# Rotary chunk ahead of the up projections, and the norm's sums behind the adds, in a two-layer mixing stage

## What was changed

The rotary tiles 4 and 5 get the first chunk of query weights, and so come ahead of tiles 0 to 3 (the host packs the weights in that order); the banks and the counts that others wait for follow. VectorE makes the rotation right after the gates' scaling, in a scratch tile of its own, and diagonals 6 and 7 right behind the root and the lows of tiles 2 and 3, no longer during attention; ScalarE evicts tiles 6 to 9 together behind diagonals 4 and 5. The branch steps beside attention start one step earlier. In the tail VectorE does adds and low halves first and all eight sums last, and ScalarE all eight high halves ahead of the squares.

```diff
-    PARTS_AT = {s: 2 if s < 16 else 3 for s in range(6, 20)}
-    U_LOW = (1, 2, 3, 4, 5, 8, 6, 7, 9, 10, 11, 12, 13, 14)
+    PARTS_AT = {s: 3 if 16 <= s < 18 else 2 for s in range(5, 20)}
+    U_PLACE = (3, 4, 5, 6, 1, 2, 7, 8, 9, 10, 11, 12, 13, 14)
...
-        return bank[i % 4] if i < 6 else bank[(i - 4) % 4] if i < 10 else bank[(5, 6, 7, 4)[i - 10]]
+        return bank[(2, 3, 0, 1, 0, 1, 2, 3, 0, 1)[i]] if i < 10 else bank[(5, 6, 7, 4)[i - 10]]
...
 mix2_pe:
-        for i in range(2):
+        for i in (4, 5):
...
         values(0)
-        for i in range(2, 6):
+        for i in range(4):
...
-            if i >= 4:
-                pe.wait_ge(u_lo.sem, u_lo(l, U_LOW[i - 4]))
+            if i >= 2:
+                pe.wait_ge(u_hi.sem, u_hi(l, U_PLACE[i + 2]))
             mm = column_tile(pe, ch, u_bank(i)[:, :], 3, lambda k: cq_hi[:, k, :], lambda k: cq_lo[:, k, :], first=3 * (i % 2))
...
-            if i == 4:
+            if i == 2:
                 pe.wait_ge(branch_y.sem, branch_y(l, 2 * MH))
                 pe.wait_ge(bs_sq.sem, bs_sq(l, 4))
...
         for i in range(6, 10):
-            if i < 8:
-                pe.wait_ge(u_lo.sem, u_lo(l, U_LOW[i - 4]))
-            else:
-                pe.wait_ge(u_hi.sem, u_hi(l, i - 3))
+            pe.wait_ge(u_lo.sem, u_lo(l, U_PLACE[i - 6]))
...
-            for k, at in ((4, 1), (5, 1), (6, 3), (7, 4)):
+            for k, at in ((4, 0), (5, 0), (6, 2), (7, 3)):
                 if s == at:
                     branch_spread(k)
 mix2_act:
-        u_high(0)
-        u_high(1)
+        u_high(4)
+        u_high(5)
         for h in range(MH):
             branch_out(h, 4, MH)
-        u_high(2)
         act.wait_ge(cknorm.lo.sem, cknorm.lo(l, 2))
         act.wait_ge(branch_y.sem, branch_y(l, 2 * MH))
         for k in range(4):
             act.activation(probs[:, k, :], branch_tile(4 + k), ACT.Square).then_inc(bs_sq.sem, 1)
-        for i in range(3, 8):
+        for i in range(4):
             u_high(i)
         act.wait_ge(root_s.sem, root_s(l, 3 * ROOT_STEPS))
         for k in (4, 5):
...
             last.then_inc(bs_dg.sem, 1)
-        u_high(8)
-        u_high(9)
+        for i in range(6, 10):
+            u_high(i)
 mix2_dve:
-        u_low(0)
-        u_low(1)
         for k in range(4):
             v.wait_ge(zr_ev.sem, zr_ev(l, 6 + k))
             v.tensor_tensor(gates[:, k, :], gates[:, k, :], zrows[:, :], ALU.mult).then_inc(z_ev.sem, 1)
+        q_rope(0)
+        q_rope(1)
+        u_low(0)
+        u_low(1)
+        v.wait_ge(bs_tot.sem, bs_tot(l, 1))
+        root_on_dve(v, 32, bank[4][:, 0:32], 64, l, 2)
         u_low(2)
         u_low(3)
-        v.wait_ge(bs_tot.sem, bs_tot(l, 1))
-        root_on_dve(v, 32, bank[4][:, 0:32], 64, l, 2)
-        q_rope(0)
-        u_low(6)
-        u_low(7)
-        q_rope(1)
-        for i in range(8, 14):
+        branch_diagonals(6)
+        branch_diagonals(7)
+        for i in range(6, 14):
             u_low(i)
...
-        add_tiles(v, add_mix, ffn3norm, l,
-                  lambda k: plain_low(v, ffn3norm, l, lambda d: p2[:, l, FN0 + d:FN0 + d + 1], k))
+        for d in range(KD):
+            add_mix(d)
+            if d >= 1:
+                plain_low(v, ffn3norm, l, lambda k: p2[:, l, FN0 + k:FN0 + k + 1], d - 1)
+        plain_low(v, ffn3norm, l, lambda k: p2[:, l, FN0 + k:FN0 + k + 1], KD - 1)
+        norm_dve_sum(v, ffn3norm, l)
...
-    def plain_act(act, n, l, gain, ready):
-
-        for k in range(KD):
-            ready(act, k)
-            act.activation(hh[:, k, :], x[:, k, :], ACT.Copy, scale=gain(k)).then_inc(n.hi.sem, 1)
+    def plain_act(act, n, l, gain, ready, behind=0):
+
+        for k in range(KD + behind):
+            if k < KD:
+                ready(act, k)
+                act.activation(hh[:, k, :], x[:, k, :], ACT.Copy, scale=gain(k)).then_inc(n.hi.sem, 1)
+            if k < behind:
+                continue
+            k -= behind
             act.wait_ge(n.sum.sem, n.sum(l, max(k - 1, 0)))
             act.activation(sq[:, k % 2, :], x[:, k, :], ACT.Square).then_inc(n.sq.sem, 1)
         norm_act_root(act, n, l)
```

More of the change, by code:

```diff
@@ L323, in program @@
     qn_hi = place("qn_hi", [MH, S], F32R, at=hh_at)
-    qn_lo = place("qn_lo", [MH, S], F32R, at=hh_at + MH * S * 4)
+    qr_hi_at, qr_lo_at = hh_at + MH * S * 4, hh_at + (MH + 2) * S * 4
     mpt_hi = [place(f"mprobsT_hi{e}", [T, S], F32R, at=(region, branch_at)[e]) for e in range(2)]
@@ L327, in program @@
     branch_dg = place("branch_diagonals", [4, 8, P])
[L328 to L331, removed]
+    qn_lo = place("qn_lo", [MH, S], F32R)
+    qr_hi = place("qr_hi", [2, S], F32R, at=qr_hi_at)
+    qr_lo = place("qr_lo", [2, S], F32R, at=qr_lo_at)
     qr_swap = place("qr_swap", [2, S], at=qr_hi_at)
@@ L870, in plain_act, with ffn_act @@
         norm_act_root(act, n, l)
-    def ffn_act(act, f, l, gain, ready, conv):
-        plain_act(act, f.norm, l, gain, ready)
+    def ffn_act(act, f, l, gain, ready, conv, behind=0):
+        plain_act(act, f.norm, l, gain, ready, behind)
         with act.Fori(0, KF // 2) as i:
@@ L1754, in u_chunk @@
     def u_chunk(l, i):
-        return mix2_chunk(l, U_CHUNK + (0, 0, 1, 1, 2, 2, 3, 3, 3, 3, 4, 4, 4, 4)[i])
+        return mix2_chunk(l, U_CHUNK + (1, 1, 2, 2, 0, 0, 3, 3, 3, 3, 4, 4, 4, 4)[i])
     def u_bank(i):
-        return bank[i % 4] if i < 6 else bank[(i - 4) % 4] if i < 10 else bank[(5, 6, 7, 4)[i - 10]]
+        return bank[(2, 3, 0, 1, 0, 1, 2, 3, 0, 1)[i]] if i < 10 else bank[(5, 6, 7, 4)[i - 10]]
     def u_parts(i):
@@ L1907, in mix2_pe @@
         landed(pe, ch)
-        for i in range(2):
+        for i in (4, 5):
             for k in range(3):
-                b = (3 * i + k) * P
+                b = (3 * (i - 4) + k) * P
                 mm = mm3(pe, u_bank(i)[:, :], wh[:, ch.slot, b:b + P], wl[:, ch.slot, b:b + P], cq_hi[:, k, :], cq_lo[:, k, :],
                          k == 0, k == 2)
-                if i == 1 and k == 2:
+                if i == 5 and k == 2:
                     mm.then_inc(Ring.done, 1)
-                beside(72 + 3 * i + k)
+                beside(72 + 3 * (i - 4) + k)
         pe.wait_ge(far_at.sem, far_at(l, 2))
         values(0)
-        for i in range(2, 6):
+        for i in range(4):
             ch = u_chunk(l, i)
@@ L1936, in branch_spread @@
         def branch_spread(k):
-            pe.wait_ge(bs_dg.sem, bs_dg(l, k - 3))
+            pe.wait_ge(bs_dg.sem, bs_dg(l, 4))
             pe.wait_ge(u_lo.sem, u_lo(l, 14))
@@ L2162, in u_high @@
             if i in (4, 5):
-                act.wait_ge(u_hi.sem, u_hi(l, i + 1))
+                act.wait_ge(u_hi.sem, u_hi(l, U_PLACE[i]))
                 swap_halves(act, qr_swap[:, i - 4, :], qr_raw[:, i - 4, :], 32, qrswap_s[i - 4].sem)
@@ L2206, in beside_attention @@
         def beside_attention(s):
-            for k, at in ((4, 2), (5, 3), (6, 5), (7, 5)):
+            for k, at in ((4, 1), (5, 2), (6, 3), (7, 4)):
                 if s == at:
@@ L2379, in u_low @@
             hi, lo = u_parts(i)
-            v.wait_ge(u_hi.sem, u_hi(l, i + 1))
+            v.wait_ge(u_hi.sem, u_hi(l, U_PLACE[i]))
             if i < 4:
@@ L2391, in q_rope @@
             if e == 1:
-                v.wait_ge(u_lo.sem, u_lo(l, U_LOW[4]))
-            v.tensor_tensor(sq[:, 0, :], qr_raw[:, e, :], mcos[:, :], ALU.mult).then_inc(qrrope.sem, 1)
-            v.tensor_tensor(sq[:, 1, :], qr_swap[:, e, :], msin[:, :], ALU.mult).then_inc(qrrope.sem, 1)
+                v.wait_ge(u_lo.sem, u_lo(l, U_PLACE[4]))
+            v.tensor_tensor(rt[:, 0, :], qr_raw[:, e, :], mcos[:, :], ALU.mult).then_inc(qrrope.sem, 1)
+            v.tensor_tensor(rt[:, 1, :], qr_swap[:, e, :], msin[:, :], ALU.mult).then_inc(qrrope.sem, 1)
             v.wait_ge(qrrope.sem, qrrope(l, done + 2))
-            v.tensor_tensor(sq[:, 0, :], sq[:, 0, :], sq[:, 1, :], ALU.add).then_inc(qrrope.sem, 1)
+            v.tensor_tensor(rt[:, 0, :], rt[:, 0, :], rt[:, 1, :], ALU.add).then_inc(qrrope.sem, 1)
             v.wait_ge(qrrope.sem, qrrope(l, done + 3))
-            v.tensor_scalar(hi, sq[:, 0, :], 1.0, None, ALU.mult).then_inc(qrrope.sem, 1)
+            v.tensor_scalar(hi, rt[:, 0, :], 1.0, None, ALU.mult).then_inc(qrrope.sem, 1)
             v.wait_ge(qrrope.sem, qrrope(l, done + 4))
-            v.tensor_tensor(lo, sq[:, 0, :], f32(hi), ALU.subtract).then_inc(u_lo.sem, 1)
+            v.tensor_tensor(lo, rt[:, 0, :], f32(hi), ALU.subtract).then_inc(u_lo.sem, 1)
         def branch_diagonals(k):
@@ L2465, in ahead_of @@
         def ahead_of(s):
[L2466 to L2469, removed]
+            for k, at in ((4, 1), (5, 2), (6, 3), (7, 4)):
                 if s == at:
                     branch_scale(k)
-            for k, at in ((4, 4), (5, 4), (6, 6), (7, 6)):
+            for k, at in ((4, 3), (5, 3), (6, 5), (7, 5)):
                 if s == at:
@@ L2587, in _ @@
                 mix2_act(act, l)
```

(4 more changed lines are left out.)

## What the kernel has to compute

```python
def second_block(x, ...):
    for l in range(DEPTH):                       # DEPTH = 2
        h = rmsnorm(x, attn_norm[l])
        z = h @ w_in[l]
        (c_q, c_kv, k_rope, g_q, g_k, g_v, g_lr, g_g, r_q, r_k, r_v, r_g) = jnp.split(z, split_points, axis=-1)
        y_a = mla_branch(c_q, c_kv, k_rope, mla_q_norm[l], mla_w_uq[l], mla_kv_norm[l], mla_w_ukv[l], ...)
        y_a = head_rmsnorm(y_a, mla_out_norm[l]).reshape(B, S, 4 * 128)
        y_b = gla_branch(g_q, g_k, g_v, g_lr, g_g, ...)
        y_c = retention_branch(r_q, r_k, r_v, r_g, ...)
        x = x + jnp.concatenate([y_a, y_b, y_c], axis=-1) @ w_out[l]
        h = rmsnorm(x, ffn_norm[l])
        u = h @ ffn_w_up[l]
        a, bv = u[..., :D_FF], u[..., D_FF:]
        a = causal_dwconv_2(a, ffn_conv_w[l], ffn_conv_b[l])
        x = x + (jax.nn.silu(a) * bv) @ ffn_w_down[l]
    return rmsnorm(x, final_norm)

def mla_branch(c_q, c_kv, k_rope, q_norm, w_uq, kv_norm, w_ukv, cos, sin):
    q = (rmsnorm(c_q, q_norm) @ w_uq).reshape(B, S, 4, 128 + 64)         # the up projections
    q_nope, q_rope = q[..., :128], apply_rope_2(q[..., 128:], cos, sin)
    kv = (rmsnorm(c_kv, kv_norm) @ w_ukv).reshape(B, S, 4, 128 + 128)
    k_nope, v = kv[..., :128], kv[..., 128:]
    k_r = apply_rope_2(k_rope[:, :, None, :], cos, sin)[:, :, 0, :]
    return mla_attention(q_nope, q_rope, k_nope, k_r, v)                 # causal softmax attention
```

## Where the time went without the edit

| | |
|---|---|
| median of 3 runs | 3785.07 us (3781.32 to 3787.12) |
| the profiled execution | 3785.83 us, span in the trace 3784.0 us |
| TensorE matmul busy | 3582.2 us (95%) |
| VectorE busy | 2052.9 us (54%) |
| ScalarE busy | 1012.5 us (27%) |
| GpSimd busy | 1927.8 us (51%) |
| mean granted TensorE clock | 0.975 |
| chain that ended last | PE 64%, DVE 20%, issue 8%, ACT 6% |

### One profiled run, no edit

The page is one execution under the profiler, slowest core; times in us unless marked ns, Lnnn a source line. Parts: engine busy times, 40 slices in busy tenths (PEclk is TensorE's granted clock), DMA queues, the critical chain, the costliest instruction groups (busy, mean ns, idle before and its releaser), DMA issues.

```text
span 3784.0 us, 44359 instructions
## 1 busy us (share of the span) xinstructions
PE 3582.2 (95%) x16768; PEld 2922.7 (77%) x16768; DVE 2052.9 (54%) x3091; ACT 1012.5 (27%) x1699; POOL 1927.8 (51%) x1177
## 2 busy tenths in 40 slices
PE   6999998989999999998999999898899999889998
PEld 5888776878888888876787888677788787778877
DVE  5552597636542554289645552266656437665641
ACT  2110146232110111035523110144323204432320
POOL 4666451436666666652253666522366662236664
PEclk9999998999999999998999999998999999899999
DMA  3333381313333333346141333353123235312322
GB/s 115 96 98 97 90 186 45 118 55 95 97 96 99 95 100 94 96 128 143 40 139 51 95 100 94 102 125 85 45 89 99 87 120 127 84 45 89 99 87 88
DMA packets 106829, 362.57 MB, mean 96 GB/s; under 512 B 14320, under 2 KB 14992, under 8 KB 106128
## 3 DMA queue, kind: packets, MB, share of 16 engines
q1 hardware_dynamic: 91792, 319.54, 27.5%
q0 software_dynamic: 8640, 31.46, 4.5%
q10 hardware_dynamic: 6208, 8.92, 0.9%
HBM read 317.40 MB, written 2.10 MB: 84 GB/s over the span
## 4 chain that ended last, share of the span: by engine, by line
PE 64%; DVE 20%; issue 8%; ACT 6%; DMA 1%; POOL 0%; DVEq 0%; ACTq 0%; SPq 0%; POOLq 0%
PE banks L555 21%; PE banks L556 20%; PE banks L557 20%; DVE diagonals L911 4%; DVE squares L915 1%; DVE bias L1571 1%; DVE conv_acc L1596 1%; DVE square_sum L675 1%; DVE diagonals L1596 1%; DVE best L1567 1%; ACT diagonals L880 1%; PE banks L1842 1%; DVE scaled L919 1%; DVE diagonals L907 1%; DMA w_raw<-mid 1%
## 5 line engine op out<-in xcount | busy, mean ns | idle before, releaser
L591 POOL CAST w_hi<-w_raw 128x1024 fp32r<-128x1024 f32 (+1 forms) x540 | 564.8, 1046 | 1480.7 <-PE banks L557 1367.2
L596 POOL TENSOR_TENSOR w_lo<-w_raw,w_hi 128x1024 fp32r<-128x1024 f32 (+1 forms) x508 | 1232.6, 2426 | 40.7
L555 PE MATMUL banks<-h_hi,w_hi 128*128 128x512 f32 x2928 | 1160.5, 396 | 51.9 <-DVE x L2503 19.4
L556 PE MATMUL banks<-h_lo,w_hi 128*128 128x512 f32 x2928 | 1146.7, 392 | 0.0
L557 PE MATMUL banks<-h_hi,w_lo 128*128 128x512 f32 x2928 | 1146.2, 391 | 0.0
L555 PEld LDWEIGHTS banks<-h_hi,w_hi 128*128 128x128 f32 x2928 | 554.0, 189 | 187.9 <-issue 33.7
L557 PEld LDWEIGHTS banks<-h_hi,w_lo 128*128 128x128 f32 x2928 | 553.9, 189 | 117.1
L556 PEld LDWEIGHTS banks<-h_lo,w_hi 128*128 128x128 f32 x2928 | 554.6, 189 | 111.7
L555 PE MATMUL banks<-act_hi,w_hi 128*128 128x512 f32 x1056 | 412.3, 390 | 8.5 <-DVE act_lo L921 8.5
L557 PE MATMUL banks<-act_hi,w_lo 128*128 128x512 f32 x1056 | 411.8, 390 | 0.0
L556 PE MATMUL banks<-act_lo,w_hi 128*128 128x512 f32 x1056 | 411.7, 390 | 0.0
(11 more groups left out here) (396 smaller groups left out, 4458.7 us busy)
## 6 DMA issues: line engine op xcount, KB each, us to landing
w_raw<-gu SPq DMA_DIRECT2D x176, 512.0 KB, 3.5
w_raw<-mid SPq DMA_DIRECT2D x120, 512.0 KB, 3.6
w_raw<-up SPq DMA_DIRECT2D x88, 512.0 KB, 3.5
w_raw<-dn SPq DMA_DIRECT2D x96, 448.0 KB, 3.3
w_raw<-mix SPq DMA_DIRECT2D x62, 512.0 KB, 3.5
w_lo<-w_raw POOLq DMA_DIRECT2D x50, 512.0 KB, 5.0
w_raw<-dn SPq DMA_DIRECT2D x48, 512.0 KB, 3.5
w_raw_third<-mid SPq DMA_DIRECT2D x10, 512.0 KB, 5.8
```

Of the source, the lines that this page charges most:

```text
L555: pe.matmul(out, w_hi, m_hi, start=start, stop=False, skip_group_check=True)
L556: pe.matmul(out, w_hi, m_lo, start=False, stop=False, skip_group_check=True)
L591: g.tensor_copy(wh[:, ch.slot, 0:width], raw_tile(ch, width)).then_inc(Ring.hi[ch.slot], 1)
L596: eng.tensor_tensor(wl[:, ch.slot, 0:width], raw_tile(ch, width), f32(wh[:, ch.slot, 0:width]), ALU.subtract).then_inc(Ring.split[ch.slot], 1)
```

## A guess before measuring

TensorE was taken to bound the kernel, at 95% of the span. About 6.5 us in front plus 9.5 us in the tail made 16 us a layer, 32 us for two: 3753 us, range 3742 to 3769.

## On the chip

The kernel needs nearly the same time, 0.42% less.

| | before | after |
|---|---|---|
| median of 5 runs | 3785.07 us (3781.32 to 3791.39) | 3770.94 us (3762.25 to 3774.19) |
| ratio | | 0.9958, 95% interval 0.9946 to 0.9971 |
| the profiled execution | 3785.83 us, span 3784.0 us | 3762.25 us, span 3760.4 us |
| TensorE matmul busy | 3582.2 us | 3573.7 us |
| mean granted clock | 0.975 | 0.98 |

The change takes 14 us off, where 32 were forecast, and the time lies 2 us above the forecast range.

What follows compares the result with a forecast made beforehand.

Steps and rivals of the forecast that it cites:

- the front: Ahead of attention: second rotary chain leaves the key lows' way, removing most of a 7.3 us wait; net 5 to 8 us a layer.
- the tail: Ahead of the FFN: adds and lows first, sums last, removing a 9.7 us wait; net 7 to 11 us a layer.
- The branch totals: Beside attention: rotary swap issues ahead of the branch evictions on ScalarE may delay these totals by 1 us.
- The first half of the step: Tail: the seventh residual add lands with TensorE's last product, so the 9.7 us wait goes nearly whole.
- The second half: Tail: eight sums need 6 to 15 us against some 11 us of FFN products; 0 to 4 us return as wait.
- A tile of one add and one low half: Tail: with adds and lows alone, each tile needs about 1.6 us.
- The slow clock: Behind the wait ahead of the FFN: about 2 us of slow clock goes along with the 9.7 us wait.
- The forecast's way to a slower kernel: Sums take 23 us, totals no earlier, keys hold scores as long: about 3790 us; chance 0.02 of slower by over 0.2%.

## Looking back

### Why the prediction was right about the front and wrong about the tail

The main cause of the measured 14 us is the front, that is the rotary queries first and their rotation out of the key low halves' way: with the old tail put back, the kernel took 3770.63 us against 3770.94 us for the whole change and 3785.04 us before. The new tail (adds and low halves first, all eight sums last) by itself took 3782.16 us, a ratio of 0.9995 with an interval that holds 1.

**The front, forecast at 6.5 us a layer: right in its mechanism, and near in size.** It gave 14.4 us in two layers (interval 8 to 19). The step was that the second rotary chain moves into time in which VectorE waits and the last key low lands about when TensorE ends the value products. In the trace after, it lands 1.2 us behind them in the second layer (3267.06 against 3265.83), and the scores wait 1.3 us for it in one layer and not at all in the other, against 7.3 us in each before. The front was run only as a whole, so which of its moves carries how much is not shown.

The size agrees in part by luck. From the first up projection to the last head product TensorE stood idle for 9.8 to 10.2 us a layer in the traces with the old front and for 4.1 to 6.7 us in those with the new one, which is 3 to 6 us of the 7.2 us a layer. The rest is mainly the granted clock of that passage (0.92 to 0.94 with the old front, 0.95 to 0.99 with the new one), and that differs between executions of the same code.

Smaller points missed:

- The branch totals were to come 1 us later behind the rotary swap issues; in fact their 0.8 us wait went.
- A wait came that was not forecast, 1.5 and 3.4 us: the branch spread now stands one step earlier in attention and needs all value lows. In the second layer the half clock came with it: 0.50 for 5.4 us from its start at 3269.60.
- The sixteen diagonals ahead of the key lows took 7.82 us in the second layer and 4.08 us in the first, where before they took 3.3 us (eight in 1.65 us, eight in 1.64 us). The longest took 2.49 us, the median 0.28 us, and GpSimd was at work in that stretch (a subtraction from 3256.16 to 3258.56, a cast and a subtraction from 3260.53 to 3264.19). That this leaves the keys their last 1.3 us of wait is argued, not tried.

**The tail, forecast at 9.5 us a layer: wrong.** By itself it gave 2.9 us in both layers by the medians, not told from none, and beside the new front nothing. The first half of the step held: the seventh add came 1.1 us after TensorE was free, not 9.7. The second half, that the eight sums would hide behind the FFN's first products and give back 0 to 4 us, failed in three terms:

- A tile of one add and one low half was taken at 1.6 us, which has room for a low half of 0.74 to 0.93 us, as in the trace before. From the third to the last tile it took (3368.81 - 3357.54) / 5 = 2.25 us, since every other low half took 2.3 us. So the sums began 7.4 us after TensorE's last head product, where 2 had been assumed.
- The sums took 11.4 us, within the forecast 6 to 15, and ended 4.9 us after the products that should cover them. With 1.4 us of waiting for the last low half, 6.3 us came back.
- The slow clock was booked as gone with the wait. It moved: behind the 4.9 us, the totals and the second pair of products took 9.7 us against 6.4 before (3384.51 to 3394.18, 3412.37 to 3418.76), while the first pair, its low-half wait included, gained only 0.8 us (12.85 against 13.66).

From the last head product to the spread of the norm that makes 8.6 us less wait ahead of the FFN's first product, 0.8 less in the first pair, 4.9 more wait ahead of the totals and 3.3 more behind it: -8.6 - 0.8 + 4.9 + 3.3 = -1.2 us in this layer.

The cause behind the late sums is GpSimd, which at that time makes the FFN's weight halves. With its subtraction cut to two columns for five chunks, low halves that began with no GpSimd operation under way took 0.74 us, the sums 6.6 us in place of 11.4, and the kernel 3749.04 us; with the sums cut to one column, and GpSimd as it is, 3753.31 us. Both lose the wait ahead of the totals, and the time they give back is 22 and 18 us, near the 16 us by which the tail had fallen short (19 forecast, 3 by the medians). The trace before showed this already: the sum of 2.88 us ended 0.55 us behind a GpSimd subtraction (3387.80 against 3387.25). It was read as a reason to move the sums, when what made it slow holds up whichever VectorE operation with both operands in SBUF stands in that place.

The forecast's way to a slower kernel was all sums at 2.88 us each, totals as late as before, and keys late behind ScalarE's diagonals. The eight sums took 11.4 us and not 23, the totals came 18.8 us after the last head product and not 23.3, and the scores waited at most 1.3 us for the keys.

### What to carry to other kernels

When a wait is shortened by putting work behind it, follow that work to the next point that needs it, with durations taken from the stretch it will run in, not from its best row. If an operation is stretched by another engine, moving it to later leaves its successor in its place to be stretched. And the slow clock behind a wait went here only where no other wait took that wait's place: the granted clock behind the totals was 0.50 after the 4.9 us wait, and 1.00 with the sums cut to one column, where they did not wait.

### What the runs showed of the hardware

**VectorE behind GpSimd.** A low half that overlaps a GpSimd operation ends 0.55 us after it: 3360.39 against 3359.84, 3361.84 against 3361.29, 3364.65 against 3364.10. So its length follows GpSimd's end and not its own work, as if it stood until GpSimd is done. The casts take 1.50 us in place of 1.04 between such operations, so GpSimd stands too. The residual adds, which read one operand from PSUM, keep 0.67 us in the midst of a subtraction (3366.02).

The Trainium skill, in "SBUF — State Buffer", section "Who interferes with whom", says that a VectorE instruction with two SBUF inputs contends with a GpSimd instruction that reads SBUF. The low halves agree. By the same section of the Trainium skill, a VectorE instruction with at most one SBUF input does not contend as long as it is outside the 2-port modes, and in these modes the one that issues first holds the shared ports for the whole instruction while the other blocks. The adds agree. One SBUF input alone was no protection here: in the kernel before, the tail's first sum, which only copies the first square, took 2.59 us behind a subtraction, and 0.41 us in the kernel after with none under way (3373.05). In which mode it ran, the trace does not show.

```profile
3380.58 2.69 POOL L596 TENSOR_TENSOR w_lo<-w_raw,w_hi 128x1024 fp32r<-128x1024 f32 x1
...
3380.96 2.59 DVE L672 TENSOR_SCALAR square_sum<-squares 128x512 f32<-128x512 f32 x1
```

**The clock behind narrow products.** The 32 branch-total products of two columns each took 5.71 and 5.68 us in the profiled execution before, and 3.70 and 3.70 us in the kernel with the new tail alone, whose front is the same code; with the new front they took 3.63 us twice, but 4.84 and 4.32 us with the sums cut to one column. The granted clock differs with it: in the first layer of the kernel before it was 0.62 in these products and 0.50 in the 5.6 us behind them, in that of the changed kernel 1.00 in them and in the 4.1 us behind them. The way from the 32 products of `pair` and `vgr` (gated linear attention) ahead of them to the first score varies too: 44.65 and 41.78 us in the first layer for the old front (2585.04 to 2629.69, 2583.42 to 2625.20), 33.38 to 35.90 us for the new one. So the same code takes up to 3 us more or less from one execution to the next in this passage; what decides it was not tried. It is part of why the two profiled executions differ by 23.6 us where the medians differ by 14.1; another 2.5 us of it had come about before the changed stage began (VectorE's first evictions there start at 2469.3 and 2466.8).
